# ScalarE's function tables loaded by one-element instructions in the projections and samples, and one Sigmoid for all gates

## The edit

The feature units and the samples get one-element activations on ScalarE whose results are not used: an Exp behind a unit's Sigmoids, a Sigmoid behind its Exps, an Exp behind the fourth Silu of a sequence, a Silu behind its big Exp. The gates leave PSUM by a Copy, and two Sigmoids in the tenth feature unit cover them all.

```diff
+GATES_AT = 9
@@ projections
+        cell = sc.sb("pr_cell", [P, 2 * len(UNITS)])
@@ nsa_scalar
                         if n == 2:
-                            act.activation(gate[0:m, t * 24:(t + 1) * 24], ps[0:m, b + 256:b + 280], ACT.Sigmoid, scale=scale).then_inc(gates_made, 1)
+                            act.activation(gate[0:m, t * 24:(t + 1) * 24], ps[0:m, b + 256:b + 280], ACT.Copy, scale=scale).then_inc(gates_made, 1)
@@ features_scalar
                 act.activation(f_sw[:, 0:w], ps[:, 5 * BANK:5 * BANK + w], ACT.Sigmoid, bias=vec[:, 0, hp:hp + 1]).then_inc(gates_ready, 1)
                 act.activation(a, ps[:, 6 * BANK:6 * BANK + w], ACT.Sigmoid, bias=vec[:, 1, hp:hp + 1]).then_inc(gates_ready, 1)
+                if n == GATES_AT:
+                    act.wait_ge(gates_made, TT)
+                    act.activation(gate[:, 0:24 * (TT - 1)], gate[:, 0:24 * (TT - 1)], ACT.Sigmoid)
+                    act.activation(gate[0:NS, 24 * (TT - 1):], gate[0:NS, 24 * (TT - 1):], ACT.Sigmoid)
+                act.activation(cell[0:1, 2 * n:2 * n + 1], vec[0:1, 0, 0:1], ACT.Exp)
                 yield
                 yield
...
                 act.activation(f_pw[:, 0:w], f_sw[:, 0:w], ACT.Exp, scale=-E05).then_inc(decays, 1)
+                act.activation(cell[0:1, 2 * n + 1:2 * n + 2], vec[0:1, 0, 0:1], ACT.Sigmoid)
@@ scan_with_samples
+        cell = sc.sb("sa_cell", [64, 2 * NB])
@@ sample_scalar
                     act.activation(hid[:, n // 2, n % 2, :, 0:63], ps[:, b:b + 126].rearrange("p (g c) -> p g c", g=2),
                                    ACT.Silu, bias=bias[:, n:n + 1]).then_inc(hid_ready, 1)
+                    if n == 3 and c < NB:
+                        act.activation(cell[0:1, 2 * c:2 * c + 1], cst["ident"][0:1, 0:1], ACT.Exp)
...
                 act.activation(s_[:, :], s_[:, :], ACT.Exp, bias=st[:, 12:13], scale=-1.0, accum_out=st[:, 13:14]).then_inc(s_exp, 1)
+                act.activation(cell[0:1, 2 * c + 1:2 * c + 2], cst["ident"][0:1, 0:1], ACT.Silu)
```

## What the kernel has to compute

```python
# layer(x, ...)
xn = rms_norm(x, p['norm_mix'])
proj = xn @ p['w_in']                              # queries, keys, values, gates, RWKV columns
o_nsa = nsa_attention(q, gates, kv_all, win_ext, ...)
o_rw, wkv_new, shift_new = rwkv_mixer(p_rw, shift_prev, wkv_prev, p)
x = x + jnp.concatenate([o_nsa, o_rw], axis=-1) @ p['w_out']
f, conv_new = conv_ffn(rms_norm(x, p['norm_ffn']), conv_prev, p)

# in rwkv_mixer: sigmoid, then exp, for each feature
w = -jax.nn.softplus(-(p['rw_w0'] + jnp.tanh(wa) @ p['rw_w_b'])) - 0.5
decay = jnp.exp(-jnp.exp(w))                       # = exp(-exp(-0.5) * sigmoid(...))
a = jax.nn.sigmoid(p['rw_a0'] + aa @ p['rw_a_b'])

# in compress_blocks, and in nsa_attention for each of three branches
jax.nn.silu(flat @ w1) @ w2
p_c = masked_softmax(s_c, ...)                     # exp; p_s and p_w likewise
g = jax.nn.sigmoid(g_blk)                          # 24 gates per position
o = g[..., 0:1] * o_c + g[..., 1:2] * o_s + g[..., 2:3] * o_w
```

## The kernel as it stood

| | before |
|---|---|
| median of three runs | 4017.85 us |
| span of the profiled execution | 4014.3 us |
| TensorE (PE) busy | 3838.9 us (96%) |
| VectorE (DVE) busy | 2012.6 us (50%) |
| ScalarE (ACT) busy | 1128.5 us (28%) |
| GpSimd (POOL) busy | 1692.6 us (42%) |
| PE busy in 190 to 430 us (projections, second half, to the stage after) | 214.60 of 240 us |
| PE busy in 460 to 1000 us (scan with samples, then the prompt's attention) | 509.07 of 540 us |

### Its profile

How to read it: one execution, slowest core, us unless ns; L and a number is a source line. 1 busy time by engine, 2 the same in 40 slices (tenths; PEclk the granted TensorE clock), 3 DMA queues, 4 the chain that set the end, 5 groups by cost and what they waited for, 6 DMA issues and landing times. The chain is left out here.

```text
span 4014.3 us, 83834 instructions
## 1 busy us (share of the span) xinstructions
PE 3838.9 (96%) x34271; PEld 3504.2 (87%) x34271; DVE 2012.6 (50%) x4751; ACT 1128.5 (28%) x2486; POOL 1692.6 (42%) x2284
## 2 busy tenths in 40 slices
PE   8998899989999999999999988999899999999998
PEld 8988788866699999999899877888665999999997
DVE  6587544457545514415456874444674454144253
ACT  3154233347721000000212532333477210000002
POOL 5633222136754434434355322222367644344442
PEclk9998999989999999999999989999999999999998
DMA  4254433220032131131323553332200411311312
GB/s 130 84 166 160 128 90 87 70 96 7 13 123 65 43 126 54 48 132 41 109 91 94 160 171 105 85 87 71 95 9 13 138 53 48 132 46 57 120 43 95
DMA packets 201776, 349.65 MB, mean 87 GB/s; under 512 B 72898, under 2 KB 135490, under 8 KB 200514
## 3 DMA queue, kind: packets, MB, share of 16 engines
q1 hardware_dynamic: 201394, 344.29, 27.6%
HBM read 253.03 MB, written 95.90 MB: 87 GB/s over the span
## 5 line engine op out<-in xcount | busy, mean ns | idle before, releaser
L2601 POOL CAST wr_hi<-wr_raw 128x256 fp32r<-128x256 f32 x584 | 262.5, 449 | 905.1 <-PE ps L2636 899.5
L2603 POOL TENSOR_TENSOR wr_lo<-wr_raw,wr_hi 128x256 fp32r<-128x256 f32 x584 | 549.0, 940 | 46.7
L2636 PE MATMUL ps<-xh,wr_hi 128*128 128x384 f32 x2064 | 453.5, 328 | 0.0
L2636 PE MATMUL ps<-xl,wr_hi 128*128 128x384 f32 x2064 | 453.1, 327 | 0.0
L2636 PE MATMUL ps<-xh,wr_lo 128*128 128x384 f32 x2064 | 453.0, 327 | 0.0
L1379 POOL TENSOR_TENSOR rc_CT<-rc_AT,rc_masks 128x256 f32<-128x256 f32 x192 | 135.7, 725 | 529.8 <-DVE rc_AT L1414 412.6
L2703 ACT ACTIVATE de_c<-de_c 128x1088 f32<-128x1088 f32 (+1 forms) x44 | 49.1, 1115 | 1098.3 <-DVE de_c L2813 1098.3
L2636 PEld LDWEIGHTS ps<-xh,wr_hi 128*128 128x128 f32 x2064 | 349.0, 188 | 0.3
L2636 PEld LDWEIGHTS ps<-xh,wr_lo 128*128 128x128 f32 x2064 | 348.8, 188 | 0.0
L2636 PEld LDWEIGHTS ps<-xl,wr_hi 128*128 128x128 f32 x2064 | 348.8, 188 | 0.0
L2636 PE MATMUL ps<-de_mixh,wr_hi 128*128 128x384 f32 (+3 forms) x1440 | 321.4, 331 | 8.1 <-DVE de_mixl L2738 8.1
(11 more groups left out here) (456 smaller groups left out, 7605.7 us busy)
## 6 DMA issues: line engine op xcount, KB each, us to landing
sa_kvp<-in_cache SPq DMA_DIRECT2D x128, 256.0 KB
scr_xres<-de_x SPq DMA_DIRECT2D x56, 544.0 KB, 2.7
de_x<-scr_xres SPq DMA_DIRECT2D x56, 544.0 KB, 3.6
wr_raw<-in_w_gate SPq DMA_DIRECT2D x42, 512.0 KB, 3.6
wr_raw<-in_w_up SPq DMA_DIRECT2D x42, 512.0 KB, 3.6
rc_arbk<-scr_arbk SPq DMA_DIRECT2D x32, 512.0 KB, 4.4
wr_raw<-in_w_down SPq DMA_DIRECT2D x32, 512.0 KB, 3.7
pr_raw<-in_w_rw SPq DMA_DIRECT2D x28, 512.0 KB, 4.5
```

The source lines that it names most:

```text
L2601: pool.tensor_copy(hi[:, k, :], raw[:, k, :]).then_inc(w_hi, 1)
L2603: pool.tensor_tensor(lo[:, k, :], raw[:, k, :], f32(hi[:, k, :]), ALU.subtract).then_inc(w_ready, 1)
L2636: m = pe.matmul(ps[:, (bank + b) * BANK:(bank + b) * BANK + cols], w[rows, k, :], x[rows, k, o:o + cols], start=(k == 0 and i == 0), stop= ...
```

## Forecast, written ahead of the run

The prediction took TensorE to bound the kernel and summed 4017.85 us, less 2 for the early Exp loads, plus 5 for copies delayed by the new Silu load, to about 4021 us, range 4006 to 4034 us.

## On the chip

Change in run time: +0.22%.

| | before | after |
|---|---|---|
| median of nine runs each | 4013.37 us (4005.41 to 4021.37) | 4022.27 us (4016.24 to 4030.76) |
| ratio after to before | | 1.0022, 95% interval 1.0014 to 1.0031 |
| span of the profiled execution | 4014.3 us | 4019.7 us |
| scan with samples, layer 1 and 2 (from TensorE's first matmul of the stage to that of the next) | 478.5, 478.0 us | 482.0, 483.2 us |
| projections, second half, layer 1 and 2 (read likewise) | 181.7, 183.1 us | 180.5, 181.4 us |

The kernel became 8.9 us slower (4022.27 - 4013.37; by the ratio's interval 6 to 12 us). In the profiled executions the scan stages lost 3.5 and 5.1 us, the projections gave back 1.2 and 1.7 us, and the prompt's attention and the dense part agree within 0.5 us.

The account below looks back on a forecast made before the run.

Parts of the forecast that it names:

- The new Silu load falls straight behind the big Exp and delays the copies: Samples: a 1.28 us load delays the scan's copies that TensorE's next step needs; 5 us more.
- the term for the waits: Samples: a quarter of the Silu load gets past TensorE's other work, 0.3 us in each of 16 samples, 5 us.
- That a delay costs only its wait: Samples: the delayed copies were priced at 0.3 us in each of 16 samples, with nothing further added.
- the sum: Whole kernel: 4017.85 - 2 + 5, about 4021 us.
- Moving the Silu loads saves nothing: Samples: these loads already start before the wait that holds their work, 0.3 us idle before, 197.8 us behind; no gain.
- I give the early Exp 2 us: Samples: moving the 16 Exp loads, at most 20.5 us of ScalarE, gains 2 us over both layers.
- Nothing, at most a few us, from the projections: Projections and the gates' late Sigmoid: little gain, as TensorE's large wait, 9.0 us, is for VectorE's rotation.
- The strongest way to the other side: Samples: Exp loads bind the selection chain to the big Exp; 16 us less, 4002 us; chance of faster 0.22.
- within 0.2%: Whole kernel: time within 0.2%, chance 0.48, against 0.22 for faster and 0.30 for slower.

## Looking back

### Why the prediction was partly right

The main cause: the one-element Silu behind each sequence's big Exp puts a 1.28 us table load, and 0.20 us of its own, ahead of copies out of PSUM that TensorE is about to need. Taken out, the kernel is level with the one before (ratio 1.0004, 0.9995 to 1.0012, where the whole change has 1.0022); alone in the kernel before it makes 1.0013 (1.0004 to 1.0022); moved behind those copies it costs nothing that can be measured (1.0001, 0.9992 to 1.0010). In the three pairs of kernels that differ by it alone (1.0022 and 1.0004; 1.0014 and 0.9995, both without the early Exp; 1.0013 and the kernel before) it costs 5 to 8 us.

- **"The new Silu load falls straight behind the big Exp and delays the copies": right, and the term for the waits was well sized.** I took 0.3 us for each of 16 sequences, 5 us. TensorE's waits for the three copies grew by 2.7 us in a layer (sa_pT 0.3 to 1.8, rc_ys 0 to 1.0, rc_bkr 1.4 to 1.6), 5.4 us in two, 0.34 us per sequence.
- **That a delay costs only its wait: a step that the sum left out.** It had no term for TensorE's clock. With two more loads in the same place, which took 4098.85 us, the effect is plain: in the scan stages TensorE was idle for 46.1 us more than after the change, and busy for 30.2 us more with the same matmuls, at a granted clock of 0.92 and 0.93 for 0.98 and 0.97. For the change itself it is not shown. The scan stages of both layers in the kernel before (window and its us, busy time of PE, PEld, DVE, ACT and POOL with counts, granted clock, DMA share and GB/s):

```profile
375.47:853.94 478.47, 445.26 (x7605) 391.40 (x7605) 217.93 (x638) 151.55 (x355) 113.78 (x159) 0.97 0.36 102
2369.72:2847.75 478.03, 445.70 (x7604) 391.86 (x7605) 217.54 (x638) 151.49 (x355) 113.68 (x159) 0.98 0.35 102
```

  After the change these stages have TensorE busy for 446.01 and 447.36 of 482.00 and 483.15 us: 6.2 us more idle and 2.4 us more busy. But busy time with the same matmuls differs more between single executions: with both early instructions of the samples out it was 451.27 and 452.52 us. Over all recorded runs the mean of the granted clocks was 0.9781 in the changed kernel (nine runs) and 0.9794 in the one before (35 runs), which points the same way; but the other two kernels with the early Silu in that place (0.9785, 0.9791) and the three without it or with it behind the copies (0.9786, 0.9790, 0.9799) lie across each other.
- **"Moving the Silu loads saves nothing": right.** The Silus' idle time rose by 21.0 us, the 20.5 us of the 16 loads that had been done in it.
- **"I give the early Exp 2 us", as a gain: wrong.** TensorE's wait for what comes of that Exp went (0.4 us), and another, for the scan's rc_XX, grew from 4.0 to 4.6 us; without the early Exp both come back. The waits leave nothing of the gain, and the times lean the other way: with the Exp the ratio is 1.0022 for 1.0014, and without the early Silu 1.0004 for 0.9995. A cost of 3 to 4 us fits both pairs, and neither is clear of noise.
- **"Nothing, at most a few us, from the projections": right.** That part alone has the ratio 0.9995 (0.9986 to 1.0003): a gain of 2 us or none. TensorE's wait for the rotation fell from 9.0 to 6.9 us in the first layer, and one of 1.6 us came in its place.
- **The strongest way to the other side, 16 us faster by a shorter chain to the big Exp:** it did not happen. TensorE's wait for the big Exp is 3.6 us before and after.
- **The time and the class.** 4021 us was forecast and 4022.27 measured, but part of that agreement is chance: the sum set out from 4017.85 us, the median of three runs, where nine gave 4013.37; from there the same sum gives 4016.4, 5.9 us too low. The forecast change was 3 us, the measured one 8.9 (0.22%, interval 0.14 to 0.31%). I gave "within 0.2%" the largest chance, 0.48; the measured 0.22% lies just beyond that edge, as slower, to which I had given 0.30, and its interval reaches to both sides.

What stays open: how much of the 8.9 us is clock, whether the early Exp costs 3 to 4 us or nothing, and whether the early loads of the projections gain 2 us or nothing. An early activation that needs no load was not put in the Silu's place, so the load and the instruction are priced together; the load is 1.28 of the 1.48 us.

### What to carry to other kernels

A table load that stands in the idle time before the instruction that needs it is already free, and the mark is a load with no idle time before it and much behind it (0.3 us, then 197.8 before the Silus). Moving such a load earlier gained nothing here and put it ahead of something else: look at what follows on the same engine in its new place, and who waits for that, before looking at what it leaves. On a kernel whose TensorE is 96% busy a delay shows in full once the slack in its place is used up: two more loads in each of these places, 47 us in sum, came back as 47.8 us of TensorE's waits.

### What the runs showed of the hardware

- A table load took 1283 ns in all its places, and a switch little more: after the change, the load began 0.02 us behind the end of the big Exp's last instruction and the next activation 0.02 us behind the load (583.95, 583.97, 585.27 us). The Trainium skill, "ScalarE: Activation LUTs", section "What ACT_TABLE_LOAD costs", gives 1283 ns as well, and the trace agrees; it adds a drain of about 1380 ns to each switch, and no such time stands before or behind the loads here. The measurement decides.
- Before the change 16 loads for the compressed Exp and 18 for the Silu had 0.3 us idle before them in each group, while the Silus behind them waited 197.8 us and the Exps 6.6 us; 24 loads before the decays' Exp had 45.0 us idle before them, and waited themselves. So a load may run while its activation waits for a semaphore, but not always. Why was not tried.
- Short waits took more than their length. In the kernel with three table loads where the change puts one behind each big Exp, 47.8 us of new waits came with a granted clock of 0.92 and 0.93 over the scan stages, where it had been 0.98 and 0.97, and the kernel lost some 75 us to the changed one. In one such place TensorE waited for 4.0 us, the clock fell from 1.0 (2.4 GHz) to 0.50 (1.2 GHz) in the course of it, and the 32 matmuls behind took 1.97 us for 1.15. The Trainium skill, "TensorE: Matmul & The Clock Gate", section "HAM oscillation", describes a kernel that waits for data between its groups of matmuls and is throttled again each time; this trace agrees.
